# Expert up biases from resident tables by row group, added in one burst of four matmuls

## What was changed

Both tables lie in four row groups of 32 partitions, one for each quarter of 512 columns. A group holds the three bf16 parts of 8 experts in 24 rows, and the table has four such layers for 32 experts; it is zeroed by GpSimd and filled by 12 DMAs; a 13th brings the selectors. For each expert GpSimd copies the layer of its bias rows and its selector to two fixed tiles. TensorE adds all four quarters in one burst behind slot 13 of the expert before: half 0 gets its bias as the last matmul of its bank, half 1 as the first, so U10 and U11 now start there. The end of half 1 is signalled by its last weight matmul, and ScalarE passes on that slot's release.

```diff
+        bsel = sb("bias_selector", [P, P], BF16)
+        brow = sb("bias_rows", [P, 512], BF16)
...
-        def slot_matmuls(pe, n, j, B, it, keys, s_hi, s_lo, k0, finish=()):
+        def slot_matmuls(pe, n, j, B, it, keys, s_hi, s_lo, k0, finish=(), biased=False):
 
             pe.wait_ge(lo_w[j % RING], nslot(n, j) + 3)
             for k2 in range(2):
                 k = k0 + k2
                 for i, key in enumerate(keys):
-                    first = k == 0
+                    first = k == 0 and not biased
                     if first:
                         pe.wait_ge(B.free_sem(key), B.before(it, key))
                     out = B.tile(key)[:, :]
@@ -2191,9 +2198,21 @@
             if not finish:
                 ins.then_inc(used[j % RING], 1)
 
-        def add_bias(pe, e, B, key, col):
-            pe.matmul(B.tile(key)[:, :], selb[:, ds(e, 1), :].rearrange("p a s -> p (a s)"), biasb[:, col:col + 512],
-                      start=False, stop=True).then_inc(B.fill_sem(key), 1)
+        def biases(pe, n, B0, it0, par0, B1, it1, par1):
+            U1 = [(par1, "U10"), (par1, "U11")]
+            pe.wait_ge(bias_ready, 2 * n + 2)
+            for key in U1:
+                pe.wait_ge(B1.free_sem(key), B1.before(it1, key))
+            for q in range(4):
+                rows = slice(32 * q, 32 * q + 3 * GRP)
+                B, key = (B0, (par0, f"U0{q // 2}")) if q % 2 == 0 else (B1, U1[q // 2])
+                ins = pe.matmul(B.tile(key)[:, :], bsel[rows, :], brow[rows, :], start=q % 2 == 1, stop=q % 2 == 0)
+                ins.then_inc(B.fill_sem(key) if q % 2 == 0 else bias_used, 1)
+
+        def pool_bias(pool, n, e):
+            pool.wait_ge(bias_used, 2 * n)
+            pool.tensor_copy(brow[:, :], biasb[:, ds(e // GRP, 1), :].rearrange("p a s -> p (a s)")).then_inc(bias_ready, 1)
+            pool.tensor_copy(bsel[:, :], selb[:, ds(e % GRP, 1), :].rearrange("p a s -> p (a s)")).then_inc(bias_ready, 1)
 
...
-                slot_matmuls(pe, n, j, B, it, keys, x_hi, x_lo, 2 * (j - 4))
+                slot_matmuls(pe, n, j, B, it, keys, x_hi, x_lo, 2 * (j - 4), keys if j == 7 else (), True)
                 if j == 5:
                     pe.wait_ge(actd, 2 * n + 1)
                     pe_turn(pe, B, it, (par, "A0"), an, 0)
-            for i, key in enumerate(keys):
-                add_bias(pe, e, B, key, F * i + 512)
...
-                for i, key in enumerate(first):
-                    add_bias(pe, e + 1, B, key, F * i)
+                biases(pe, n + 1, B, it, par, B, it + par, 1 - par)
...
+            last = (par, "U11")
+            act.wait_ge(B.fill_sem(last), B.count(it, last))
+            act.sem_inc(used[3], 1)
...
-        def pool_block(pool, n, B, it, par, nxt, nxt2):
+        def pool_block(pool, n, e, B, it, par, nxt, nxt2):
+            if nxt:
+                pool_bias(pool, n + 1, e + 1)
             if nxt2:
                 pool_gather(pool, B, it, (par, "M"))
...
-            pe.wait_ge(bias_in, 32)
-            for i, key in enumerate(keys):
-                add_bias(pe, 0, pro, key, F * i)
             pe.wait_ge(bd_done, NT)
+            biases(pe, 0, pro, 0, 0, main, 0, 0)
...
+            pool.wait_ge(bias_in, 16 * BIAS_LOADS)
+            pool_bias(pool, 0, 0)
...
-            sp.dma_start(biasb[:, :], bias_dram).then_inc(bias_in, 16)
-            sp.dma_start(selb[:, :, :], ext["c_selb"].bitcast(BF16).rearrange("p (e s) -> p e s", e=E)).then_inc(bias_in, 16)
+            sp.wait_ge(bias_clear, 1)
+            sp.dma_start(selb[:, :, :], ext["c_selb"].bitcast(BF16).rearrange("p (e s) -> p e s", e=GRP)).then_inc(bias_in, 16)
+            for q in range(4):
+                for part in range(3):
+                    rows = slice(32 * q + GRP * part, 32 * q + GRP * part + GRP)
+                    sp.dma_start(biasb[rows, :, :], bias_dram[E * part:E * part + E, 512 * q:512 * q + 512]
+                                 .rearrange("(t i) n -> i t n", i=GRP)).then_inc(bias_in, 16)
...
+            pool.memset(biasb[:, :, :], 0.0).then_inc(bias_clear, 1)
...
-    selb = np.zeros((3 * E, E, P))
-    for part in range(3):
-        selb[E * part + np.arange(E), np.arange(E), :] = 1.0
+    selb = np.zeros((P, GRP, P))
+    for q in range(4):
+        for part in range(3):
+            selb[32 * q + GRP * part + np.arange(GRP), np.arange(GRP), :] = 1.0
...
-        for name, shape, dt in (("over", [P, 2 * NOV + 1], I32), ("biasb", [3 * E, 2 * F], BF16), ("selb", [3 * E, E, P], BF16),
+        for name, shape, dt in (("over", [P, 2 * NOV + 1], I32), ("biasb", [P, E // GRP, 512], BF16), ("selb", [P, GRP, P], BF16),
```

More of the change, by code:

```diff
@@ L1453 @@
 GROUP = 5
+GRP = 8
 FAR = 4096
@@ L2121, in experts @@
         bias_in = sem("bias_in")
+        bias_clear = sem("bias_rows_cleared")
+        bias_ready = sem("bias_rows_ready")
+        bias_used = sem("bias_rows_used")
         bd_filled = sem("own_bias_filled")
@@ L2142, in experts @@
         nslot = lambda n, j: 3 * n + j // RING
+        BIAS_LOADS = 4 * 3 + 1
         def load(sp, n, j, part, e, kp):
@@ L2523, in lead_in @@
                     slot_matmuls(eng, n, j, B, it, keys, x_hi, x_lo, 2 * j)
-                for i, key in enumerate(keys):
-                    add_bias(eng, e, B, key, F * i)
+                biases(eng, n, B, it, 0, B, it, 0)
             if what == "act":
@@ L2546, in lead_in @@
                 pool_gather(eng, B, it, (0, "M"))
+                pool_bias(eng, n, e)
         block = ctx.enter_context(nc.Block())
@@ L2559, in body @@
                 if what == "pool":
-                    pool_block(eng, n, B, it, par, nxt, nxt2)
+                    pool_block(eng, n, e, B, it, par, nxt, nxt2)
             with eng.Fori(0, PAIRS - 1) as i:
@@ L2704, in router_constants @@
     tri = np.concatenate([1.0 * (p[:, None] < p[None, :]), np.ones((P, P))], axis=1)
-    selb = np.zeros((3 * E, E, P))
-    for part in range(3):
-        selb[E * part + np.arange(E), np.arange(E), :] = 1.0
+    selb = np.zeros((P, GRP, P))
+    for q in range(4):
+        for part in range(3):
+            selb[32 * q + GRP * part + np.arange(GRP), np.arange(GRP), :] = 1.0
     b16 = lambda v: (v.astype(np.float32).view(np.uint32) >> 16).astype(np.uint16)
-    return {"c_router": rc, "c_lim": lim, "c_tri": b16(tri), "c_selb": b16(selb.reshape(3 * E, E * P)),
+    return {"c_router": rc, "c_lim": lim, "c_tri": b16(tri), "c_selb": b16(selb.reshape(P, GRP * P)),
             "c_iota": np.arange(T + P, dtype=np.float32) + 1.0}
```

## The program it belongs to

```python
def expert_block(args):                      # xb: 128 tokens x 1024, e: the expert
    xb, e = args
    hcat = xb @ w_up[e] + b_up[e]            # w_up[e]: 1024 x 2048, b_up[e]: 2048
    return clamped_swiglu(hcat) @ w_down[e] + b_down[e]

def clamped_swiglu(hcat):
    gate, lin = hcat[:, :D_EXPERT], hcat[:, D_EXPERT:]
    gate = jnp.minimum(gate, SWIGLU_LIMIT)
    lin = jnp.clip(lin, -SWIGLU_LIMIT, SWIGLU_LIMIT)
    return (lin + 1.0) * (gate * jax.nn.sigmoid(SWIGLU_ALPHA * gate))
...
y_buf = lax.map(expert_block, (x_buf, blk_expert)).reshape(P, D)
```

## Baseline

| what | before |
|---|---|
| median of 3 runs | 1728.58 us (1727.95 to 1729.02) |
| span of the profiled execution | 1726.3 us |
| TensorE busy in the span | 1633.2 us, 95% |
| VectorE busy | 1475.3 us, 85% |
| ScalarE busy | 1105.6 us, 64% |
| GpSimd busy | 214.1 us, 12% |
| HBM read and written | 278 GB/s over the span |
| chain that ended last | TensorE 61%, DMA 4%, VectorE 2% |

### Its profile

One profiled execution on the slowest core, in us unless ns is written; L12 is line 12 of the kernel. 1 busy time (PEld: TensorE's weight loads), 2 busy tenths in 40 slices (PEclk: granted clock), 3 DMA queues, 4 the chain that ended last, 5 costly groups with the idle time before them and its releaser, 6 DMA issues.

```text
span 1726.3 us, 33791 instructions
## 1 busy us (share of the span) xinstructions
PE 1633.2 (95%) x12579; PEld 1331.1 (77%) x12580; DVE 1475.3 (85%) x1715; ACT 1105.6 (64%) x1080; POOL 214.1 (12%) x135
## 2 busy tenths in 40 slices
PE   7999899889896999999999999999999999999994
PEld 6778787678675787888888888888888888888883
DVE  5585677776576899999999999999999999999995
ACT  5643525423325777777777777777777777777773
POOL 0001111010103011111111111111111112111110
PEclk9999989989897999999999999999999999999997
DMA  6231101000338999999999999999999999999993
GB/s 201 74 100 55 37 9 30 9 21 15 131 127 282 375 386 371 380 381 378 370 364 380 379 377 372 376 375 375 378 363 374 376 376 375 361 379 376 380 377 124
DMA packets 207631, 473.33 MB, mean 274 GB/s; under 512 B 18701, under 2 KB 29403, under 8 KB 207355
## 3 DMA queue, kind: packets, MB, share of 16 engines
q1 hardware_dynamic: 197179, 442.74, 69.6%
q0 software_dynamic: 9792, 27.28, 7.1%
q10 hardware_dynamic: 576, 2.10, 0.3%
HBM read 454.35 MB, written 26.08 MB: 278 GB/s over the span
## 4 chain that ended last, share of the span: by engine, by line
PE 61%; DMA 4%; DVE 2%; issue 1%; ACT 1%; SPq 0%; DVEq 0%; POOLq 0%; ACTq 0%
PE bank L2185 19%; PE bank L2188 19%; PE bank L2186 19%; PE bank L2211 3%; DMA w_raw<-in_expert_w_up 2%; PE bank L2195 2%; DVE moe_w_lo L2171 1%; DMA moe_x_gathered<-hn_rows,moe_gather_rows 0%; ACT moe_w_hi L2167 0%; DMA x<-sum_rows 0%; DMA sum_rows<-moe_y,moe_scatter_rows 0%; DVE moe_x_lo L2222 0%; PE bank L2203 0%; DVE x L2653 0%; DVE moe_a_lo L2222 0%
## 5 line engine op out<-in xcount | busy, mean ns | idle before, releaser
L2171 DVE TENSOR_TENSOR moe_w_lo<-w_raw,moe_w_hi 128x2048 fp32r<-128x2048 f32 x384 | 867.8, 2286 | 46.9 <-ACT moe_w_hi L2167 44.9
L2167 ACT ACTIVATE moe_w_hi<-w_raw 128x2048 fp32r<-128x2048 f32 x384 | 736.1, 1917 | 124.4 <-PE bank L2188 110.1
L2185 PE MATMUL bank<-moe_w_hi,moe_x_hi 128*128 128x512 f32 x1024 | 406.9, 397 | 0.3 <-DVE moe_x_lo L2222 0.2
L2186 PE MATMUL bank<-moe_w_hi,moe_x_lo 128*128 128x512 f32 x1024 | 399.9, 391 | 0.0
L2188 PE MATMUL bank<-moe_w_lo,moe_x_hi 128*128 128x512 f32 x1024 | 399.5, 390 | 0.0
L2188 PEld LDWEIGHTS bank<-moe_w_lo,moe_x_hi 128*128 128x128 f32 x1024 | 192.7, 188 | 41.9
L2185 PEld LDWEIGHTS bank<-moe_w_hi,moe_x_hi 128*128 128x128 f32 x1024 | 192.7, 188 | 40.4 <-DVE moe_x_lo L2222 1.3
L2186 PEld LDWEIGHTS bank<-moe_w_hi,moe_x_lo 128*128 128x128 f32 x1024 | 192.9, 188 | 38.0
L2185 PE MATMUL bank<-moe_w_hi,moe_a_hi 128*128 128x512 f32 x512 | 209.7, 410 | 1.4 <-DVE moe_a_lo L2222 1.4
L2188 PE MATMUL bank<-moe_w_lo,moe_a_hi 128*128 128x512 f32 x512 | 200.3, 391 | 0.0
L2186 PE MATMUL bank<-moe_w_hi,moe_a_lo 128*128 128x512 f32 x512 | 200.2, 391 | 0.0
(11 more groups left out here) (341 smaller groups left out, 2077.1 us busy)
## 6 DMA issues: line engine op xcount, KB each, us to landing
w_raw<-in_expert_w_up SPq DMA_DIRECT2D x512, 512.0 KB, 8.4
w_raw<-in_expert_w_down SPq DMA_DIRECT2D x256, 512.0 KB, 8.8
proj_w_raw<-in_w_in SPq DMA_DIRECT2D x36, 384.0 KB, 3.3
mixer_bias_table<-in_att_bias SPq DMA_DIRECT2D x16, 256.0 KB, 2.6
x<-in_w_o SPq DMA_DIRECT2D x8, 512.0 KB, 6.5
sum_rows<-x SPq DMA_DIRECT2D x5, 512.0 KB, 4.0
x<-in_x ACTq DMA_DIRECT2D x4, 512.0 KB, 5.7
x<-in_x SPq DMA_DIRECT2D x4, 512.0 KB, 3.7
```

Source lines behind the costliest of these rows:

```text
L2167: act.activation(w_hi[:, j % RING, :], raw[:, j % RAW, :], ACT.Copy).then_inc(hi_w[j % RING], 1)
L2171: eng.tensor_tensor(w_lo[:, j % RING, :], raw[:, j % RAW, :], w_hi[:, j % RING, :].bitcast(F32), ALU.subtract)\
L2185: pe.matmul(out, s_hi[:, k, :], w_hi[:, j % RING, w], start=first, stop=False)
L2186: pe.matmul(out, s_lo[:, k, :], w_hi[:, j % RING, w], start=False, stop=False)
```

## Expected

TensorE was taken to bound the expert loop; 0.88 us less about 0.42 saves 0.46 us an expert, 14.7 us over 32 experts, with perhaps 1 us lost at the start: 1715 us, between 1708 and 1724.

## On the chip

About level: a run takes 0.24% less time than it did.

The kernel with the change took 1723.52 us (median of 11 runs, 1721.43 to 1729.43) beside 1729.02 us for the kernel before (11 runs, 1725.87 to 1734.67): a ratio of 0.9976, 95% interval 0.9965 to 0.9987, about 4 us faster (5.5 us between the two medians). The profiled execution has a span of 1722.5 us against 1726.3.

A forecast was written before the change was run, and what follows sets the result against it.

The forecast's parts named there:

- Which engine sets the pace, before: Expert loop: TensorE, busy 35.00 of 35.00 us, sets the pace, so time taken from it shortens the expert.
- The burst: Bias matmuls of each expert: four side by side, about 0.42 us in place of two pairs costing 0.88 us.
- The rival that it named: Bias burst: four matmuls run one after another, each tile change costs a step; some 0.2 us more an expert, about 1735 us; slower: 0.05.
- The saving an expert: Expert loop: 0.46 us saved for each expert, 14.7 us over 32 experts.
- the weights allow it: Weight transfers in the loop: DMA moved 383 GB/s early, 373 later; 1.3% more than 373 is 378, so weights keep up.
- the start: Ahead of the first expert: 13 small loads and the first copies may cost about 1 us.
- GpSimd's copies: Each expert: two copies run an expert ahead, GpSimd is busy 5 us of 35, so they cost nothing.

## Looking back

### Why the prediction was wrong

It forecast 1715 us, 14 us less than before; the kernel took 1723.5, at the upper end of the stated 1708 to 1724, and gained 4 to 5.5 us. What it said of TensorE came out, what it said of the weights and of the start did not. The main cause is the weights: with the change it is often their transfers and no longer TensorE that set the length of an expert, and with 4% of the weight bytes left out the changed kernel took 1715.7 us.

- **Which engine sets the pace, before.** It took TensorE for the bound of the expert loop. That was right: with 4% of the weight bytes left out, the kernel before still took 1728.6 us (1729.7 with all of them) and 35.75 us an expert (35.77).
- **The burst.** It put the four bias matmuls of 24 rows, now in one place of the expert, side by side and the burst at 0.42 us in place of two pairs of 0.44. That was right: in the trace all four lie within 0.39 us, and the burst delays TensorE by 0.42 us. The Trainium skill, "TensorE: Matmul & The Clock Gate", Part 3 on packing small matmuls, says that matmuls in different row groups run concurrently, and "TensorEngine Tiling (Array Packing)", Key Properties, that a change of tiling mode drains TensorE. The trace agrees with the first; a step of 0.33 us into the burst, where 0.23 is usual, fits the second. The rival that it named, four matmuls one after another with a step for each change of tile, it put at 0.2 us more an expert; with a change in and one out the sum is 4 x 0.23 + 2 x 0.23 - 0.88 = 0.5 us. It did not come about.
- **The saving an expert.** It expected 0.46 us. Where the weights keep up it is 0.49 us: 35.75 us an expert without the change and 35.26 with it, both with 4% of the weight bytes left out, and 12.9 us in all, the longer start included.
- **The step that failed: "the weights allow it".** It read 383 GB/s in one window of 35 us early in the loop as a rate that the DMA can hold, and found the 378 that it asked for below that. No kernel that moves all bytes held 383 over hundreds of us: the experts took 35.50 us on average with the change, at 378 GB/s over 700 us, and 35.56 us with 16 matmuls an expert taken away on top, at 376 (one execution, granted clock 0.98). To get to 35.26 us from 35.77 at 374 GB/s takes 374 x 35.77 / 35.26 = 379 GB/s. So the kernel before, at 374 GB/s, was within some 1% of the rates that the loop reached when transfers came late, and no wait showed it: in 700 us no engine waited for the weights. With the change ScalarE waited 33 times in 700 us for a weight transfer; behind a late slot (rounded from 1543.72 to 1545.64 us in one expert) the halves of the next token block came late as well (from 1545.65 us), and in the 700 us TensorE's weight loads waited for those 11 times. From 1459 to 1602 us the chain that ended last goes round four times without TensorE: a transfer of up weights beside GpSimd's gather and scatter takes 13 us, where the median is 9.5, then come ScalarE and VectorE up to the slot that they free, 35.8 to 36.1 us a round. The 29 experts of the loop behind the second gained 7.9 us; at 0.49 us each it would have been 14.2.
- **A term that was mis-sized: the start.** It put the small loads and the first copies at about 1 us. The start, from the four weight loads ahead of the bias tables to the scatter that ends the second expert, became 3.1 us longer, because 12 loads of 32 KB kept SyncE busy for 5.92 us, 0.49 us each, before it could issue the next weights. With one of the 12 loads the kernel took 1720.1 us, 3.4 us less than the change, and its start was 4.4 us shorter.
- **GpSimd's copies.** It said that the two copies an expert cost nothing, and no run shows a cost. With copies for the first expert alone the ratio to the kernel before was 0.9970 (0.9952 to 0.9988), and 0.9976 (0.9965 to 0.9987) with all of them, at 35.50 us an expert in both.

The two losses account for the miss in the traces: 7.9 us won in the loop less 3.1 us at the start are 4.8 us; the profiled span is 3.8 us shorter, since the change's execution came to those four weight loads 1.1 us later, with code ahead of them that takes no part in the change.

What stays open: why some long stretches go at 379 GB/s (681.60 to 999.62 us, with 35.25 to 35.78 us an expert) and the last six experts at 374, and whether the limit is the transfer rate itself, the slow transfer beside gather and scatter, or the six slots and VectorE's work that frees them, which were not varied.

### What to carry to other kernels

An engine that is busy all the time hides how close the next limit is. Before a saving is multiplied by the number of rounds, work out what rate of transfers the shorter round asks for, and set it against the mean over many rounds and not against the best window; leaving out a few per cent of the bytes, with the change and without it, tells whether the compute engine or the weights hold the loop. And small loads that stand ahead of large ones in one queue cost by their number: with the change an issue of 32 KB took SyncE 0.49 us, one of 512 KB 0.64 us (four in 2.54 us).

### What was not expected of the hardware

- The DMA share of a window was no guide to its reserve: over 700 us it was 1.04 in the kernel before, which had no wait for weights, 1.04 in the kernel with 16 matmuls fewer an expert, whose TensorE was idle for 53 of 700 us, and still 1.03 in the kernel before with 4% fewer weight bytes, at 359 GB/s.
- The rate goes up and down within an expert. In the kernel with the change the three windows below take turns at 395 and 358 GB/s; the middle one has GpSimd's gather and scatter in it.

```profile
980.00:997.00 17.00, 17.00 (x84) 13.66 (x83) 16.71 (x20) 12.86 (x10) 0.82 (x1) 1.00 1.04 395
997.00:1015.00 18.00, 18.00 (x87) 14.85 (x86) 17.07 (x13) 14.18 (x12) 5.58 (x4) 1.00 1.04 358
1015.00:1032.00 17.00, 17.00 (x83) 13.46 (x82) 16.90 (x20) 12.75 (x10) 0.54 (x1) 1.00 1.04 395
```

- The Trainium skill, "DMA: Bandwidth & Descriptors", Where 436 GB/s comes from, gives about 358 GB/s as the memory's limit for each core, its 716 GB/s divided by two cores. Here one core ran, and the measured means over 700 us are higher, 374 to 378 GB/s with gathers and scatters counted, so here the measurement decides.
